# The feed-forward part of a decoder step by seven block products instead of eight, with the norm applied ahead of them

## The chip, the cores and the metric

The kernel runs on one core of a Trainium2 chip. Times are device microseconds (us) from the first to the last instruction of one execution. TensorE (PE) multiplies matrices; VectorE (DVE), ScalarE (ACT) and GpSimd (POOL) work element by element; SyncE (SP) issues most DMA transfers.

## The reference, cut to what matters

There are 1024 prompt tokens and 8 sampled ones, 1032 rows in all, of width 1024. The part that changes, with the part behind it:

```
x  = x + (sigmoid(ga) * za + sigmoid(gb) * zb) @ w_o
a, b = split(rms_norm(x, norm_ffn) @ w_up, 2)       # w_up: 1024 x 5632
a  = causal_dwconv3(a, ffn_buf)                     # along the tokens
x  = x + (gelu(a) * b) @ w_down                     # w_down: 2816 x 1024
x  = x + sigmoid(rms_norm(x, norm_ple) @ w_ple_gate) * (p @ w_ple)   # p: 256 wide
y  = rms_norm(x, norm_final)
```

All data are float32, and so are the outputs (y, the last conv inputs and the SSM states).

## The kernel before, in words

Everything is kept transposed: features on the 128 partitions, the T = 1032 tokens along the free axis, so x is 8 tiles of 128x1032 (XT). A float32 product is made of three products in a faster format: each operand is split into a high part (a rounded copy, made by ACT) and a low part (the operand minus that copy), and hi·hi, hi·lo and lo·hi are added up in PSUM. For weights ACT writes WH (`hi`, L728) and POOL writes WL = WST − WH (`lo`, L651); for activations ACT writes the high part and DVE the low part (`split_lo` L1232, L1540). Each of the four engines and SP has its own instruction list; they meet only by semaphores, and a list is worked off strictly in order.

One output tile of a product (`product`, L1708) is k = 8 input tiles x 3 terms x 3 column chunks of 344 tokens = 72 matmuls, into one of two sets of three PSUM banks; banks 6 and 7 serve small transposes (`misc`). The stages in question:

- **w_o** (groups G_P5): 8 products of 72; DVE adds each to x (L1515), ACT squares it, POOL adds the squares (L658).
- **Feed-forward**: first w_up's tile 0 (`product_lo_last`, L2000), in whose second half the sums of squares are taken on PE (L1728). ACT takes the root, DVE inverts it (`recip`, L1304). The norm is applied after the products, when PSUM is read (L1524, L1309). Then 11 trips: four w_up tiles (two of a, two of b) and the piece of w_down for the two finished tiles of gelu(a)·b, 8 x 18 matmuls (L2026), added into XT (L1546).
- **Gate part** (groups G_P7): 8 products of 72 with w_ple_gate and 8 of 18 with w_ple (`down_out`, `last_p`) in turn, then the final norm, transposes and the output.

SP loads weights ahead (512 KB per tile of w_up, 1 MB per two tiles of w_down) whenever POOL's `lo` has freed a staging slot.

## Time and profile before

| | |
|---|---|
| time, median of 3 runs | 1572.21 us (1572.08 to 1572.91) |
| span of the profiled execution (no other time of it is on record) | 1573.7 us |
| TensorE's mean granted clock | 0.998 of full |
| busy: PE / DVE / ACT / POOL | 98% / 46% / 27% / 24% |
| matmuls | 9976 |

The profiled execution is 1.5 us above the median of the runs. A busy share is the part of the span in which an engine had an instruction in work; consecutive matmuls overlap, so one matmul's price is read from how long a run of them takes, not from the mean duration of one.

### The profile page before, as it was taken

Reading aid. Unit: us, or ns where it says so; the run is one execution under the profiler, and the core shown is the slowest. Engines: PE = TensorE matmul, PEld = TensorE weight load, DVE = VectorE, ACT = ScalarE, POOL = GpSimd, SP = SyncE. Lnnn points to the kernel's source line nnn. Section 1 sums busy time; section 2 is a strip of 40 time slices with the busy share of each in tenths; the row PEclk is TensorE's granted clock in tenths of the full one; section 3 lists DMA queues with packets and bytes.
Section 4 is the critical chain, followed back from the end, with each engine's and each line's share of the span. In section 5 each row is a group of like instructions: output and inputs, shape, how many; then the busy total and the mean of one; then the engine's idle time right before and its main releaser. Section 6 shows DMA issues by size and latency. Waiting matters only on the chain.

```text
span 1573.7 us, 23776 instructions
## 1 busy us (share of the span) xinstructions
PE 1546.7 (98%) x9976; PEld 1530.5 (97%) x9976; DVE 727.3 (46%) x783; ACT 418.8 (27%) x468; POOL 377.4 (24%) x159
## 2 busy tenths in 40 slices
PE   7999998999999999999999999999999999999998
PEld 7899998999999999999999999999999999999998
DVE  4997796233322322245353443534344353458234
ACT  6213212332323222332112021211212111145334
POOL 1121211121222124432213031221303112135141
PEclk9999999999999999999999999999999999999999
DMA  6714617432111113332111020210202021010102
GB/s 184 224 51 111 109 44 189 113 95 83 40 54 52 33 36 121 94 95 81 40 40 53 27 76 4 80 53 27 63 17 80 7 72 53 27 54 14 50 15 109
DMA packets 166500, 109.01 MB, mean 69 GB/s; under 512 B 19216, under 2 KB 158140, under 8 KB 166382
## 3 DMA queue, kind: packets, MB, share of 16 engines
q1 hardware_dynamic: 159794, 99.73, 22.8%
q10 hardware_dynamic: 6656, 8.57, 1.6%
q8 instruction: 37, 0.61, 0.2%
q14 instruction: 13, 0.11, 0.0%
HBM read 89.69 MB, written 17.51 MB: 68 GB/s over the span
## 4 chain that ended last, share of the span: by engine, by line
PE 91%; DVE 4%; DMA 2%; ACT 1%; SPq 1%; issue 1%; ACTq 0%; DVEq 0%
PE PS L1708 63%; PE PS L2026 16%; PE PS L1945 3%; PE PS L1789 2%; PE PS L2000 1%; DMA sscr<-S 1%; PE PS L1774 1%; PE PS L2130 1%; SPq L480 1%; PE PS L1898 1%; PE PS L2163 1%; PE PS L1762 1%; DMA XN<-in_x_prompt 0%; PE PS L1888 0%; DVE XT L1546 0%
## 5 line engine op out<-in xcount | busy, mean ns | idle before, releaser
L651 POOL TENSOR_TENSOR WL<-WST,WH 128x1024 fp32r<-128x1024 f32 x108 | 266.4, 2466 | 1022.1 <-ACT WH L728 1022.1
L1708 PE MATMUL PS<-XH,WH 128*128 128x344 f32 x1824 | 389.3, 322 | 2.1 <-POOL WL L651 1.5
L1708 PE MATMUL PS<-XL,WH 128*128 128x344 f32 x1824 | 387.0, 320 | 0.0
L1708 PE MATMUL PS<-XH,WL 128*128 128x344 f32 x1824 | 385.1, 319 | 0.0
L1708 PEld LDWEIGHTS PS<-XH,WH 128*128 128x128 f32 x1824 | 305.5, 188 | 3.2 <-POOL WL L651 1.8
L1708 PEld LDWEIGHTS PS<-XL,WH 128*128 128x128 f32 x1824 | 308.5, 189 | 0.0
L1708 PEld LDWEIGHTS PS<-XH,WL 128*128 128x128 f32 x1824 | 304.1, 188 | 0.0
L728 ACT ACTIVATE WH<-WST 128x1024 fp32r<-128x1024 f32 x108 | 110.2, 1021 | 311.8 <-PE PS L1708 238.1
L1546 DVE TENSOR_TENSOR XT<-PS,XT 128x1032 f32<-128x1032 f32 x88 | 108.2, 1230 | 80.1 <-PE PS L2026 78.4
L2026 PE MATMUL PS<-GH,DHW 128*128 128x344 f32 x516 | 110.3, 322 | 0.8 <-DVE XT L1546 0.7
L2026 PE MATMUL PS<-GL,DHW 128*128 128x344 f32 x516 | 109.0, 319 | 0.0
L2026 PE MATMUL PS<-GH,DLW 128*128 128x344 f32 x516 | 108.9, 319 | 0.0
L728 ACT ACTIVATE GH<-TC 128x1032 fp32r<-128x1032 f32 (+1 forms) x24 | 23.9, 994 | 269.6 <-DVE TC L1538 266.5
L1524 DVE TENSOR_TENSOR TA<-PS,RS 128x1032 f32<-128x1032 f32 x22 | 27.1, 1232 | 133.8 <-PE PS L1708 133.8
L2026 PEld LDWEIGHTS PS<-GH,DHW 128*128 128x128 f32 x516 | 86.0, 188 | 1.8 <-DVE XT L1546 1.8
L1309 DVE TENSOR_TENSOR TC<-PS,RS 128x1032 f32<-128x1032 f32 x21 | 25.9, 1233 | 133.0 <-PE PS L1708 133.0
L2026 PEld LDWEIGHTS PS<-GL,DHW 128*128 128x128 f32 x516 | 86.5, 188 | 0.0
L2026 PEld LDWEIGHTS PS<-GH,DLW 128*128 128x128 f32 x516 | 86.0, 188 | 0.0
L728 ACT ACTIVATE TB<-TB 128x1032 f32<-128x1032 f32 x22 | 23.5, 1067 | 124.0 <-DVE TB L1411 124.0
L728 ACT ACTIVATE TB<-TA,KV 128x1032 f32<-128x1032 f32 x22 | 27.6, 1255 | 103.2 <-DVE LAST L1526 103.2
L697 POOL TENSOR_TENSOR DLW<-DST,DHW 128x2048 fp32r<-128x2048 f32 x11 | 50.7, 4613 | 0.0
L728 ACT ACTIVATE XH<-XT,KV 128x384 fp32r<-128x384 f32 (+3 forms) x40 | 30.2, 805 | 76.5 <-DVE XT L1515 65.1
(338 smaller groups left out, 1920.2 us busy)
## 6 DMA issues: line engine op xcount, KB each, us to landing
WST<-in_w_up SPq DMA_DIRECT2D x44, 512.0 KB, 3.9
WST<-in_w_in SPq DMA_DIRECT2D x32, 512.0 KB, 4.7
DST<-in_w_down SPq DMA_DIRECT2D x11, 1024.0 KB, 5.0
xscr<-XT SPq DMA_DIRECT2D x1, 4128.0 KB, 15.9
WST<-in_w_o SPq DMA_DIRECT2D x8, 512.0 KB, 4.5
WST<-in_w_ple_gate SPq DMA_DIRECT2D x8, 512.0 KB, 4.5
out_y_prompt<-OUTT SPq DMA_DIRECT2D x8, 512.0 KB, 3.2
XN<-in_x_prompt ACTq DMA_DIRECT2D x6, 512.0 KB, 9.0
```

What stands on the lines that cost most here:

```text
L480: sp.dma_start(rows, sscr[q, two * NS:(two + 1) * NS, :, c, :]).then_inc(s_sc[q], 16)
L651: nc.gpsimd.tensor_tensor(WL[:, w], WST[:, slot, 0:tiles * P], WH[:, w].bitcast(F32), ALU.subtract).then_inc(s_wl, 1)
L697: nc.gpsimd.tensor_tensor(DLW[:, :], DST[:, :, :].rearrange("p f n -> p (f n)"), DHW[:, :].bitcast(F32), ALU.subtract).then_inc(s_dl, 1)
L728: copy = lambda o, i, f=ACT.Copy, **k: nc.scalar.activation(o, i, f, **k)
L1309: tt(v3(o), set3(n), v3(RS[:, :]), ALU.mult).then_inc(s_ev, 1)
L1524: tt(v3(TA[:, :]), set3(n), v3(RS[:, :]), ALU.mult).then_inc(s_ev, 1)
L1546: tt(xm, set3(n + m), xm, ALU.add).then_inc(s_ev, 1)
L1708: last = mm(PS[:, 3 * (n % 2) + c, 0:TN], ww[:, w], xx[:, cols], start=(k == 0 and r == 0), stop=(k == ks - 1 and r == 2))
L1762: last = tr(xbank(t, half)[:, m * P:m * P + w], src, IDN[0:w, 0:w])
L1789: last = mm(PS[:, 3 * (n % 2) + c, 0:UCOL[c + 1] - UCOL[c]], ww[:, ws], xx[:, k * T + UCOL[c]:k * T + UCOL[c + 1]], start=(k == 0 and r == ...
L1945: last = mm(PS[:, 3 * (n % 2) + c, 0:TN], ww[:, w], x[:, c * TN:(c + 1) * TN], start=(k == 0 and r == 0), stop=(k == CT - 1 and r == 2))
L2026: last = mm(PS[:, 3 * (n % 2) + c, 0:TN], ww[:, w], xx[:, k * T + c * TN:k * T + (c + 1) * TN], start=(k == 0 and r == 0), stop=(k == 1 an ...
```

## The change

Both feed-forward products are now done by a seven-product scheme for 2x2 blocks (Winograd's form of Strassen's). The tokens are cut into two halves of HT = 516, the width into two halves of four tiles (KH = 4), and w_up's columns into the a and the b half, so an output tile of a and its partner of b come out of seven products of 4 x 3 x 2 = 24 matmuls of 258 columns. w_down is cut likewise (KD = 11 tiles of 2816, 512 of 1024 columns): seven products of 11 steps, each step 4 x 3 x 2 = 24 matmuls of 258 columns.

What this brings along:

- The activations of w_up need four sums (S1 to S4) of blocks of the normalised x, so x is normalised before (`x_norm`): ACT takes the root of the sums on all partitions, DVE inverts it as before, then multiplies all 8 tiles of x; x itself is stored to memory (x2scr) and loaded again for the second product.
- The weights need four sums per tile f (`w_sum`, POOL), and in the second product one sum per step in five of the seven (`dn_sum`, POOL).
- gelu(a)·b is stored per tile (gscr) and loaded again in block form; in five of the seven products DVE adds two blocks of it (`dn_sum`).
- The second product has one result of 4 x 2 banks, all eight of PSUM; each result is added to or subtracted from one or two blocks of x (`dn_evict`).
- The w_ple products stand between w_o and w_up (`p_product`), are copied out by ACT, stored (pscr) and loaded again in the gate part. The five transposes of p stand between w_o's products.

The core of the diff (ellipses mark what is left out):

```
+UP_SLOT = (6, 4, 0, 2)
+UP_RUN = (0, 1, 2, 0, 3, 2, 3)
+X_A11, X_S2, X_S3, X_A12, X_S1, X_A22, X_S4 = range(7)
+NU, NA, NW = 7 * FT, 4, 7
+DN_BANK = (4, 2, 6, 0)
+DN_A = ((A11,), (A11, A12, 1), (A12, A22, -1), (A22,), (A11, A22, 1), (A21, A22, 1), (A21, A11, -1))
+DN_W = (((0, 1), (1, 1), -1), ((1, 1),), ((1, 0), (1, 1), 1), ((1, 0), (0, 0), -1),
+        ((0, 0), (1, 1), 1), ((0, 0),), ((0, 0), (0, 1), 1))
+DN_C = (((A12, 1), (A22, 1)), ((A11, -1), (A12, 1)), ((A11, 1),), ((A11, 1), (A21, 1)),
+        ((A11, 1), (A22, 1)), ((A21, 1), (A22, -1)), ((A22, 1),))
...
SP
+            w_load(0)
+            w_load(1)
+            sp.wait_ge(s_gs, 16 * KD)
+            sp.wait_ge(s_up, 7 * (FT - 1) + 1)
+            g_load(A11, 0, 4, s_ga[0])
+            g_load(A11, 4, 8, s_ga[1])
+            w_load(2)
+            w_load(3)
...
+            for s in range(4, ND):
+                w_load(s)
+                if s == 6:
+                    g_store(FT - 1)
+                    sp.wait_ge(s_gs, 16 * FT)
+                    sp.wait_ge(s_up, 7 * FT)
+                if 6 <= s < 10:
+                    g_load(A12, 3 * (s - 6), min(3 * (s - 5), KD), s_gb)
+                if s == 10:
+                    sp.dma_start(XT[:, :].rearrange("p (m t) -> p m t", t=T), x2scr.rearrange("m p t -> p m t")).then_inc(s_x2l, 16)
...
POOL
+            for f in range(1, FT):
+                up_lo(f, 0)
+                w_sum(f, 0)
+                w_sum(f, 1)
+                up_lo(f, 1)
+                w_sum(f, 2)
+                up_lo(f, 2)
+                up_lo(f, 3)
+                up_lo(f, 4)
+                w_sum(f, 3)
+                up_lo(f, 5)
+                up_lo(f, 6)
...
+            dn_sum(0)
+            for s in range(ND):
+                if s + 1 < ND:
+                    dn_sum(s + 1)
+                dn_lo(s)
...
ACT
+            for m in range(DT):
+                if m + 1 < DT:
+                    hi(G_P5 + m + 1, (m + 1) % 2, N_P5 + m)
+                act.wait_ge(s_ev, N_P5 + m + 1)
+                act.wait_ge(s_acc, m + 1)
+                copy(TC[:, :], tile(XT, m), ACT.Square).then_inc(s_sq, 1)
...
+                for k in {3: (0, 1), 4: (2, 3), 5: (4,)}.get(m, ()):
+                    p_hi(k)
...
+            p_evict(2)
+            for k in range(KH):
+                act.wait_ge(s_nx, k + 1)
+                x_hi(X_A11, k)
+            p_evict(3)
...
+            def dn_hi(s):
+                if s < NW:
+                    act.wait_ge(s_up, 7 * (FT - 1) + s + 1)
+                else:
+                    step_done(act, s - NW)
...
+            def dn_ahi(s):
+                i, k = divmod(s, KD)
+                if s >= NA:
+                    step_done(act, s - NA)
...
+            for s in range(NA - 1, ND + NA - 1):
+                if NW <= s + 4 < ND:
+                    dn_hi(s + 4)
+                if s < ND:
+                    dn_ahi(s)
...
DVE
+            for m in range(KH):
+                x_norm(m)
+            for k in range(KH):
+                x_lo(X_A11, k, k)
+            for m in range(KH, DT):
+                x_norm(m)
+            for k in range(KH):
+                x_s3(k)
+                x_s2(k)
+                if k:
+                    x_lo(X_S2, k - 1, 2 * KH + k - 1)
...
+            dn_sum(3)
+            for s in range(3, ND):
+                dn_sum(s + 1)
+                dn_lo(s)
+                if s % KD == 2 and s > KD:
+                    dn_evict(s // KD - 1)
...
PE
+            for m in range(DT):
+                group(G_P5 + m)
+                product(N_P5 + m, N_P5 + m, (m % 2) * D, DT, TH, TL, lambda k: pe.wait_ge(s_tl, k + 2))
...
+                for k in {2: (0, 1), 3: (2, 3), 4: (4,)}.get(m, ()):
+                    transpose_p(k)
...
+            def up_product(f, idx):
+
+                pe.wait_ge(s_wlu, 7 * f + idx + 1)
...
+                for k in range(KH):
...
+                    w = slice(k * P, (k + 1) * P)
+                    for r, (lo, xx) in enumerate(((0, xh), (0, xl), (1, xh))):
+                        for c in range(2):
+                            last = mm(PS[:, b + c, 0:HN], WR[:, idx, lo, w], xx[:, k * HT + c * HN:k * HT + (c + 1) * HN],
...
+            def dn_step(s):
+
+                i, k = divmod(s, KD)
+                pe.wait_ge(s_wlu, NU + s + 1)
+                pe.wait_ge(s_xcd, 4 * KH + s + 1)
+                for p in range(4):
+                    if k == 0:
+                        if i:
+                            pe.wait_ge(s_ud, 5 * FT + 4 * (i - 1) + p + 1)
...
```

In words, what the lists say there. `w_load(s)` waits until POOL's low part of step s − 4 is made; `dn_hi` and `dn_lo` are the high and low part of a step's weights (128x512), `dn_ahi` and DVE's `dn_lo` those of its activations (128x516). In DVE's list the tile-wise work of w_up stands as `second`, `third`, `b_late`, `a_late`, `b_early` (each PSUM plus one SBUF operand, 128x516), the convolution and `gated` (gelu times b); in the last tile f = 21 the activations of steps 0 to 2 are woven in, the low part of step 1 ahead of the convolution and that of step 2 ahead of `gated`. In ACT's list, in that last tile, the high weights of steps 0 to 6, the convolution's first tap and gelu stand in turn.

## Rows read from the trace of the kernel before

**Rows 1.** Page, part 1: busy us, share of the span, instructions.

```profile
PE 1546.7 (98%) x9976; PEld 1530.5 (97%) x9976; DVE 727.3 (46%) x783; ACT 418.8 (27%) x468; POOL 377.4 (24%) x159
```

**Rows 2.** Windows: busy us (and count) by engine, PE clock, DMA share, GB/s.

```profile
700.00:1400.00 700.00, 700.00 (x4443) 699.73 (x4442) 304.01 (x271) 133.82 (x120) 158.25 (x53) 1.00 0.16 47
```

**Rows 3.** Chain that ended last, from w_up's end: start, us, what, count.

```profile
1381.75 0.87 PE PS L2069 x8
1382.62 11.38 PE PS L1708 x72
...
1431.88 9.66 PE PS L2000 x60
...
1498.73 11.37 PE PS L1708 x72
1510.11 2.83 PE PS L2026 x18
...
1554.01 2.90 PE PS L2130 x24
```

**Rows 4.** Timeline of PE, end of w_o and sums of squares.

```profile
674.74 0.63 PE L2000 MATMUL PS<-XH,WH 128*128 128x344 f32 x3
...
684.16 1.90 PE L1728 MATMUL PS<-RS,ONES 128*128 128x344 f32 x6
685.64 0.58 PE L2000 MATMUL PS<-XL,WH 128*128 128x344 f32 x1
```

**Rows 5.** Groups by line and shape: busy us, mean ns, idle before.

```profile
L651 POOL TENSOR_TENSOR WL<-WST,WH 128x512 fp32r<-128x512 f32 x8 | 10.3, 1291 | 33.9 <-ACT WH L728 33.9
L1304 DVE RECIPROCAL RS<-RS 128x1032 f32<-128x1032 f32 x1 | 6.6, 6603 | 8.1 <-ACT RS L728 8.1
L1571 DVE TENSOR_TENSOR PL<-PS,PH 128x512 fp32r<-128x512 f32 x4 | 2.6, 684 | 2.0 <-ACT PH L728 2.0
L728 ACT ACTIVATE WH<-WST 128x512 fp32r<-128x512 f32 x8 | 5.1, 632 | 21.7 <-PE PS L1945 15.4 <-DMA WST<-in_w_out_a 5.8 <-ACT SC L728 0.5
L728 ACT ACTIVATE TC<-XT 128x1032 f32 x8 | 8.4, 1051 | 0.0
L728 ACT ACTIVATE RS<-PS,EP 128x1032 f32<-128x1032 f32 x1 | 1.1, 1125 | 5.2 <-PE PS L1728 5.2
```

**Rows 6.** Timelines of DVE and POOL, w_o stage, then end of feed-forward.

```profile
675.05 1.23 DVE L1515 TENSOR_TENSOR XT<-PS,TB 128x1032 f32 x1 [7.20 <-PE PS L1708]
677.91 1.29 DVE L1232 SCALAR_TENSOR_TENSOR XL<-XT,KV,XH  x1 [1.63 <-ACT XH L728]
...
1420.32 1.22 DVE L1546 TENSOR_TENSOR XT<-PS,XT 128x1032 f32<-128x1032 f32 x1
1435.24 8.08 DVE L1232 SCALAR_TENSOR_TENSOR XL<-XT,KV,XH 128x1032 fp32r<-128x1032 f32 x4
...
1419.45 3.23 POOL L714 TENSOR_TENSOR RS<-RS,TB 128x1032 f32<-128x1032 f32 x1
1434.01 2.44 POOL L714 TENSOR_TENSOR RS<-RS,TC 128x1032 f32<-128x1032 f32 x1 [0.93 <-ACT TC L728]
1437.55 3.48 POOL L714 TENSOR_TENSOR RS<-RS,TA 128x1032 f32<-128x1032 f32 x1 [1.09 <-ACT TA L728]
```

**Rows 7.** DMA issues: count, KB each, median us to landing.

```profile
uscr<-TA ACTq DMA_DIRECT2D x2, 512.0 KB, 4.7
...
TA<-yscr SPq DMA_DIRECT2D x32, 0.5 KB, 1.9
```

**Rows 8.** Windows around PE's one long wait, columns as in rows 2.

```profile
46.00:48.00 2.00, 2.00 (x18) 2.00 (x18) 1.97 (x3) 0.00 (x0) 1.52 (x1) 1.00 1.01 394
48.00:50.00 2.00, 0.40 (x4) 0.19 (x2) 1.90 (x5) 1.48 (x2) 0.37 (x1) 1.00 1.02 392
52.00:54.00 2.00, 2.00 (x8) 2.00 (x8) 1.97 (x5) 0.00 (x0) 0.00 (x0) 0.50 1.04 390
```

**Rows 9.** Waits of PE: us in total, times, longest.

```profile
PE PS L1789 <- DVE TA L1251: 3.3, 1, 3.3
```

More of the change, by code:

```diff
@@ new lines, in _ @@
+            p_evict(0)
+            up_hi(0, 0)
+            p_evict(1)
+            act.wait_ge(s_nm, 1)
+            copy(v3(RS[:, :]), set3(0), ACT.Sqrt, bias=EP[:, :], scale=1.0 / D).then_inc(s_rt, 1)
+            up_hi(0, 1)
+            up_hi(0, 2)
+            p_evict(2)
+            for k in range(KH):
+                act.wait_ge(s_nx, k + 1)
+                x_hi(X_A11, k)
+            p_evict(3)
+            up_hi(0, 3)
+            up_hi(0, 4)
+            p_evict(4)
+            up_hi(0, 5)
@@ new lines, in _ @@
+            for k in range(KH):
+                x_hi(X_A22, k)
+            up_hi(1, 0)
+            up_hi(1, 1)
+            act.wait_ge(s_xcd, 3 * KH)
+            act.wait_ge(s_sx, 3 * KH)
+            for k in range(KH):
+                x_hi(X_S4, k)
+            for f in range(FT):
+                nxt = (lambda idx: up_hi(f + 1, idx)) if f + 1 < FT else dn_hi
+                if f:
+                    first_copy(f)
+                    nxt(0)
+                    nxt(1)
+                nxt(2)
+                first_quarter(f)
+                nxt(3)
+                nxt(4)
+                if f == FT - 1:
+                    dn_ahi(0)
+                nxt(5)
+                conv_tap(f)
+                if f == FT - 1:
+                    dn_ahi(1)
+                    dn_ahi(2)
+                nxt(6)
+                gelu(f)
@@ new lines, in _ @@
+            for s in range(NA - 1, ND + NA - 1):
[3 more added lines that the diff above has]
+                    dn_ahi(s)
+                if s >= 6 * KD + 2 and early:
+                    if len(early) == 8:
+                        act.wait_ge(s_ud, 5 * FT + 24)
+                    early.pop(0)()
+            for q in range(4):
+                y_square(4 + q, KH + q, 0, 1)
+            hi(G_P7, 0, None)
+            hi(G_P7 + 1, 1, None)
@@ L1227, in _ @@
             rs_evict(1)
-            def split_lo(count, xt, m, gain):
-                dve.wait_ge(s_xh, count + 1)
-                stt(tile(XL, m), xt, gain, tile(XH, m).bitcast(F32), ALU.mult, ALU.subtract).then_inc(s_xl, 1)
             def evict_u(q):
@@ new lines, in _ @@
+            third(0)
+            for k in range(KH):
+                x_lo(X_S4, k, 6 * KH + k)
+            for f in range(FT):
+                if f:
+                    second(f)
+                    third(f)
+                b_late(f)
+                if f == FT - 1:
+                    dn_lo(0)
+                a_late(f)
+                b_early(f)
+                if f == FT - 1:
+                    dn_lo(1)
+                conv_a(f)
+                if f == FT - 1:
+                    dn_lo(2)
+                gated(f)
@@ new lines, in _, with gate_product @@
+            first_gate()
+            def gate_product(m, ready):
+                group(G_P7 + m)
+                if m == 1:
+                    pe.wait_ge(s_rt, 2)
+                else:
+                    pe.wait_ge(s_ev, N_P7 + m - 1)
+                for k in range(DT):
+                    ready(k)
+                    w = slice((m % 2) * D + k * P, (m % 2) * D + (k + 1) * P)
+                    for r, (ww, xx) in enumerate(((WH, YH), (WH, YL), (WL, YH))):
+                        for c in range(NCH):
+                            last = mm(PS[:, 3 * gate_set(m) + c, 0:TN], ww[:, w], xx[:, k * T + c * TN:k * T + (c + 1) * TN],
+                                      start=(k == 0 and r == 0), stop=(k == DT - 1 and r == 2))
+                last.then_inc(s_po, 1)
```

1003 lines of the change are left out of this document (589 added, 414 removed).

## The prediction

> **What bounds the kernel now.** I read the shares first: TensorE (PE) is busy 98% of the span [rows 1], and in the window from 700 to 1400 us, which is nearly all feed-forward, 700.0 of 700 us at full clock, while DVE works 43%, POOL 23%, and the DMA engines are used at 0.16 [rows 2]. After the first 10 us the list of PE's waits has a single one of over 3 us [rows 9]. So what PE doesn't have to multiply is gained, and what the change adds elsewhere is free only as long as PE never waits for it. The chain that ended last gives the prices: 72 matmuls of 344 columns take 11.37 us, 157.9 ns each; 24 of 264 columns, each with its own weights, take 2.90 us, 120.8 ns [rows 3]. The line through both gives 118.0 ns for 258 columns. For the rest the question is how the other engines share SBUF, and for that the timelines of DVE and POOL stand side by side [rows 6].
>
> **The matmuls.** Before: w_up 44 x 72 = 3168, w_down 88 x 18 = 1584, at 157.9 ns 750.3 us. After: 22 x 7 x 24 = 3696 and 77 x 24 = 1848 of 258 columns, at 118.0 ns 436.1 and 218.1 us. That is 96 us less if nothing waits.
>
> Sum against the profiled span: from w_o's last matmul (674.74 [rows 4]) to the first of the gate part (1431.88 [rows 3]) pass 757.1 us; 1573.7 − 757.1 = 816.6 stays. The w_ple products (8 x 2.83 us) leave the gate part and come back ahead of w_up: zero. Added: p's transposes in w_o, 2.0 (0.87 for two, five in all [rows 3]); sums of squares twice as many as the three in 1.48 us [rows 4], 3.0; the last eviction ahead of the gate part, 0.8; and 436.1 + 218.1. In all 1476.6 us and no wait. The losses follow.
>
> **Loss 1, transposes of p among w_o's products.** The third waits until DVE has emptied the bank of the first, and that work stands in ACT's and DVE's lists behind the tile that just ended: eviction 1.23, square 1.05, copy 0.6, low part 0.68 [rows 5, 6], 3.6 us in which PE has nothing queued but the transposes. The same once more after the next product: 7.3 us. Nothing covers it. Bounds 5 and 8.
>
> **Loss 2, the norm.** Before, the 6.60 us of the reciprocal [rows 5] ran beside PE's matmuls. Now x is multiplied by it first. With 0 at the end of w_o: two w_ple products, sums, root: 9.9; reciprocal: 16.5; four x_norm at 1.2: 21.3; and ACT's copy that frees a PSUM set for the sixth w_ple product stands behind the four high parts, so that it ends at 23.1. PE could have gone on at 17.1: 6 us. w_up's second product needs S2 of all tiles: from 23.9 on DVE has four x_norm, eight sums and four low parts (4 x 1.11 + 12 x 0.56 = 11.2 us), POOL twelve operations of 1.29 (15.5). Side by side PE would wait 0.4 us for it. But DVE operations on two SBUF operands and POOL operations shut each other out: four low parts took 8.08 us where one alone takes 1.29, and POOL 3.48 instead of 2.4 us; an operation that reads PSUM (1.22) passed unhindered [rows 6]. Taking out POOL's two stays, one low part holds the port (8.08 − 1.21 − 2.44)/4 = 1.11 us; half the columns, 0.56. In turn, 11.2 + 15.5 us end at 50.6, and PE waits 14 us; with the low parts of S1 and A22 later the same way 5 more. So 8 us side by side, 25 in turn; by rows 6 nearer to turn: 23.
>
> **w_up, tiles 1 to 21.** One takes 168 x 118.0 = 19.8 us on PE. POOL has 11 x 1.29 = 14.2, DVE on two SBUF operands 3.8 (two convolution taps, gelu times b): 18.0 in turn, under 19.8. The tightest wait is that of product 3 for ACT's copy of product 0, which stands behind gelu: I find 2 us to spare. Zero; to +1 us a tile if POOL falls behind.
>
> **Loss 3, the turn to w_down.** In SP's list step 7's weights stand behind the last store of gelu·b, its landing and three block loads, and in ACT's list the high weights of step 7 stand ahead of the high activations of step 3. With 0 at w_up's end: last gelu·b 10.5 (ACT: high weights of step 5, tap; DVE: low part of step 1, two taps; gelu; product); its store lands about 4 us later (4.7 for 512 KB [rows 7]); five loads of 0.26 MB at 390 GB/s [rows 8] and 1.9 us [rows 7]: 20; sum 1.29, two ACT copies 0.63 each, low part 0.7 [rows 5]: step 3 begins at 23.2 instead of 8.5. Then x is loaded (4.2 MB, 10.8 us) ahead of step 11's weights, for which step 7 waits likewise: 43.4 instead of 35.8. The first product ends at 55 to 56 instead of 31: 25 us. Bounds: 12 if the store and the first weights come early, 35 at 274 GB/s. The Trainium skill (SBUF — State Buffer, § Summary: rules for kernel authors) gives about 358 GB/s for memory to SBUF; the windows show 390 to 394. By that figure the 9 MB here would take 2 us longer; the rows decide.
>
> **Loss 4, boundaries in w_down.** All eight banks hold one result, so the next product waits until DVE has added it to x. That addition stands behind DVE's low part of three steps later, ACT's copy for which stands behind a weight copy that waits for the product's very last matmul. So after the end: 0.63 + 0.63 + 0.7, then per output tile two additions of 0.62 (between half of 1.22 [rows 6] and 0.68 [rows 5]): the first step of the next product ends 7.9 instead of 2.8 us later. Five boundaries at 5.05, one with a single target at 2.8: 28 us. Bounds 20 and 32.
>
> **Loss 5, the port in w_down.** Per step PE needs 24 x 118.0 = 2.83 us. POOL needs 1.29 per operation, DVE 0.56: with sums of weights and of activations (products 2, 4, 6, counted from 0) 2 x 1.29 + 2 x 0.56 = 3.70; with sums of weights alone (0, 3) 3.14; of activations alone (1, 5) 2.41. POOL works up to seven steps ahead and gains at each boundary. Between two boundaries PE needs 36.3 us (after the single target 34.0). POOL is held 8.6 us of them (6.3) and then has 19 operations to do for products 2 and 3, 17 for 1 and 5, 12 for 4; DVE 20 (product 3: 13). That is 41.7, 44.3, 38.1, 35.3 and 41.7 us for products 1 to 5: 5.4 + 8.0 + 4.1 + 0 + 5.4, in all 23 us. Bounds: 0 if working ahead hides it; 34 if an operation holds the port for its full time (0.70 for DVE). The Trainium skill (SBUF — State Buffer, § Who interferes with whom) says the lock is kept for the whole instruction: by that the loss would be the 34, 11 more than by the rows, which show 1.11 of 1.29 us.
>
> **Loss 6, the clock.** After PE's wait of 3.3 us its clock stood at 0.50 in the window 52 to 54 [rows 8, 9]: 1.2 instead of 2.4 GHz, which costs some 1.7 us of work each time. I count twelve waits of that length: two in w_o, two at the norm, two at the turn, six boundaries. About half cost nothing, since PE waits again: 9. Bounds 0 and 20.
>
> **Sum.** 7.3 + 23 + 25 + 28 + 23 + 9 = 115 of losses against a gain of 97: 1476.6 + 115.3 = 1592 us in the profile's terms. The span profiled lies 1.5 us above the median of the runs, less than any bound here, so I leave it.
>
> **Rivals.**
> - *Working ahead hides the port* (faster). If weights and activations are ready early enough that DVE and POOL seldom meet, loss 5 is 0 and loss 2 is 8: 1592 − 23 − 15 = 1554. It decides once the losses fall under 94 us. For it: buffers of seven and four steps, and a share of DVE and POOL that sums to 66% now [rows 2]. Against it: in w_down both have work at every moment, and both lists wait for the same matmuls. 0.24.
> - *The turn is cheap* (about the same). If the store and the weights come early enough that PE waits only for x, loss 3 is 12 and the clock falls twice less: 1592 − 13 − 4 = 1575. Against it stand the lists. 0.09.
> - *Everything in full* (slower still): the port held for the full time, the clock low at each boundary: 1592 + 11 + 11 = 1614. For it: the short stretches of matmuls between additions at a boundary. 0.15.
> - *Matmuls of 258 columns are no cheaper*, because something per matmul, such as loading weights, sets the pace: 5544 x 157.9 = 875 us, 221 more. Against it: 264 columns at 120.8 ns with new weights each [rows 3]. 0.02.
>
> The forecast has 0.50. This kernel's runs differ by 0.05%, so 0.2% (3.1 us) can be told from no change. Faster: the first rival and some of the second, 0.26; the same 0.08; slower 0.66. Range 1550 to 1622: the low end takes in the first rival, the high end the third with the turn at its upper bound less some of the rest.
>
> **What would show it.** Shares of waits on PE: a few us each after w_o's fourth and fifth product, some 25 between the w_ple products and w_up's tile 1, a wait of 10 us or more ahead of step 3 of w_down, six of 3 to 4 us for DVE's additions to XT. DVE's low parts in w_down well over 0.7 us on average, POOL's operations over 1.29. PE's clock under 1.0 in the slices after two thirds of the span. w_up's tiles 1 to 21 at 19.8 us each. Wrong it is above all if w_down takes under 275 us from its first to its last matmul (I expect 300), or if w_up's tiles take more than 20 us.

## The result, and the profile after

The changed kernel takes 1646.06 us (median of 4 runs, 1644.16 to 1648.37) against 1572.14 before: 1.0466 times as long, 95% interval 1.0451 to 1.0481. The forecast was 1592 us with a range to 1622; the sign was right, the size 54 us short. The profiled execution of the changed kernel has a span of 1644.3 us.

Page of the kernel after, part 1 and TensorE's clock from part 2 (before: [rows 1]):

```profile
PE 1504.5 (91%) x10774; PEld 1480.7 (90%) x10774; DVE 841.9 (51%) x950; ACT 543.7 (33%) x773; POOL 750.5 (46%) x487
...
PEclk9999999999999998978999999999987999999998
```

PE has 42 us less to do, by its busy time, and the span is 71 us longer: PE now waits. POOL's busy time has doubled. The clock dips where PE starts and stops: in the 16th slice (p's transposes in w_o), the 18th and 19th (the norm), the 30th and 31st (the turn to w_down) and the last.

Windows of the kernel after, columns as in [rows 2]:

```profile
700.00:1400.00 700.00, 612.58 (x4836) 605.86 (x4834) 358.92 (x373) 234.55 (x372) 483.20 (x345) 0.94 0.34 111
...
722.00:767.00 45.00, 25.91 (x166) 24.59 (x165) 32.05 (x29) 17.31 (x30) 36.72 (x25) 0.74 0.15 48
767.00:1207.00 440.00, 430.73 (x3529) 427.63 (x3529) 182.49 (x229) 147.97 (x226) 300.46 (x225) 1.00 0.25 78
1207.00:1282.00 75.00, 39.28 (x269) 38.26 (x268) 26.79 (x29) 20.13 (x33) 33.41 (x26) 0.77 0.70 259
1282.00:1514.00 232.00, 201.41 (x1584) 199.71 (x1584) 193.99 (x167) 81.70 (x134) 163.73 (x103) 0.93 0.40 130
1514.00:1644.30 130.30, 117.35 (x770) 113.92 (x769) 61.97 (x56) 60.97 (x79) 37.67 (x14) 0.95 0.28 93
```

The stretches are w_up's first tile, tiles 1 to 21, the turn with w_down's first product, products 1 to 6, and the gate part. Only in w_up's tiles 1 to 21 (767 to 1207 us) is PE busy for 98% of the time, and there too it waits a little in most tiles, as the list of its waits shows. Waits of PE in the kernel after, us in total, times, longest (before there was one of note, [rows 9]):

```profile
PE PS L2468 <- DVE XT L1940: 34.2, 6, 8.1
PE PS L2468 <- DVE AR L1929: 18.1, 2, 11.5
PE PS L2468 <- issue: 13.6, 1, 13.6
PE PS L2444 <- DVE TC L1883: 10.1, 1, 10.1
PE PS L2444 <- ACT UUP L946: 9.3, 17, 0.6
PE PS L2444 <- DVE XCL L1850: 8.5, 3, 4.3
...
PE PS L2397 <- ACT TC L946: 5.9, 1, 5.9
PE PS L2555 <- ACT TC L946: 3.9, 1, 3.9
PE PS L2367 <- DVE PL L1826: 3.7, 1, 3.7
PE PS L2370 <- DVE PL L1826: 3.7, 1, 3.7
```

L2444 is w_up, L2468 w_down, L2397 the w_ple products, L2367 and L2370 the transposes of p; "issue" means that the profile shows nothing that PE waited for. The forecast's stretches against the trace, in us (the first two end where the next one's first matmul starts, those of w_up and w_down with their own last matmul):

| stretch | forecast | measured | more |
|---|---|---|---|
| to w_o's end | 684.0 | 686.9 | 2.9 |
| w_ple products, sums, norm, w_up's tile 0 | 68.5 | 80.4 | 11.9 |
| w_up's tiles 1 to 21 | 416.3 | 440.0 | 23.7 |
| turn and w_down | 294.1 | 306.8 | 12.7 |
| gate part to the end | 120.0 | 130.2 | 10.2 |
| clock, not placed | 9 | in the rows above | −9 |
| sum | 1592 | 1644.3 | 52 |

### The profile page after: what moved, and what is told of

It is laid out like the page before. It is cut to its first block, busy times and chain, and to the rows that moved or that the text cites. A ratio compares the mean times of both kernels' runs of the same rounds, so it can differ in the third digit from the quotient of the medians.

```text
span 1644.3 us, 26071 instructions
## 1 busy us (share of the span) xinstructions
PE 1504.5 (91%) x10774; PEld 1480.7 (90%) x10774; DVE 841.9 (51%) x950; ACT 543.7 (33%) x773; POOL 750.5 (46%) x487
## 4 chain that ended last, share of the span: by engine, by line
PE 49%; POOL 16%; DVE 12%; issue 9%; ACT 7%; DMA 5%; SPq 2%; ACTq 0%; DVEq 0%; POOLq 0%
PE PS L2092 27%; POOL WR L876 6%; PE PS L2468 6%; POOL TS L872 6%; PE PS L2509 4%; DVE AR L1929 3%; PE PS L2323 2%; ACT WR L946 2%; PE PS L2444 2%; DMA RW<-in_w_down 2%; ACT TB L946 2%; DVE TB L1723 2%; PE PS L2167 2%; POOL TS L918 2%; POOL WR L924 1%
## 5 line engine op out<-in xcount | busy, mean ns | idle before, releaser
L2444 PE MATMUL PS<-XCH,WR 128*128 128x258 f32 x2464 | 406.5, 286 | 28.4 <-DVE TC L1883 10.1
L2444 PEld LDWEIGHTS PS<-XCH,WR 128*128 128x128 f32 x2464 | 345.4, 192 | 32.8 <-issue 27.1
L2468 PE MATMUL PS<-AR,WR 128*128 128x258 f32 x1848 | 240.3, 295 | 66.3 <-DVE XT L1940 34.2
L2468 PEld LDWEIGHTS PS<-AR,WR 128*128 128x128 f32 x1848 | 237.7, 202 | 68.9 <-issue 49.3
L2444 PE MATMUL PS<-XCL,WR 128*128 128x258 f32 x1232 | 252.0, 286 | 0.0
L2444 PEld LDWEIGHTS PS<-XCL,WR 128*128 128x128 f32 x1232 | 193.3, 191 | 0.0
L2092 PE MATMUL PS<-XH,WH 128*128 128x344 f32 x672 | 143.9, 322 | 1.9 <-POOL WL L818 1.3
L2092 PE MATMUL PS<-XL,WH 128*128 128x344 f32 x672 | 142.6, 320 | 0.0
L2092 PE MATMUL PS<-XH,WL 128*128 128x344 f32 x672 | 141.9, 319 | 0.0
L876 POOL TENSOR_TENSOR WR<-TS,WR 128x512 fp32r<-128x512 f32 x88 | 115.4, 1312 | 54.7 <-ACT WR L946 54.7
L2092 PEld LDWEIGHTS PS<-XL,WH 128*128 128x128 f32 x672 | 113.6, 189 | 0.0
L924 POOL TENSOR_TENSOR WR<-TS,WR 128x512 fp32r<-128x512 f32 x55 | 85.5, 1556 | 20.9 <-ACT WR L946 20.9
```

The source lines that it names most:

```text
L876: nc.gpsimd.tensor_tensor(WR[:, idx, 1, :], up_raw(f, idx), WR[:, idx, 0, :].bitcast(F32), ALU.subtract).then_inc(s_wlu, 1)
L924: nc.gpsimd.tensor_tensor(WR[:, s % NW, 1, :], raw, WR[:, s % NW, 0, :].bitcast(F32), ALU.subtract).then_inc(s_wlu, 1)
L2092: last = mm(PS[:, 3 * (n % 2) + c, 0:TN], ww[:, w], xx[:, cols], start=(k == 0 and r == 0), stop=(k == ks - 1 and r == 2))
L2444: last = mm(PS[:, b + c, 0:HN], WR[:, idx, lo, w], xx[:, k * HT + c * HN:k * HT + (c + 1) * HN], start=(first and k == 0 and r == 0), stop ...
L2468: last = mm(PS[:, DN_BANK[p] + c, 0:HN], WR[:, s % NW, lo, p * P:(p + 1) * P], AR[s % NA][:, xl, c * HN:(c + 1) * HN], start=(k == 0 and r ...
```

## The experiments

Each run is the changed kernel with the edit named, timed beside the kernel before on the same chip. All ratios are to the kernel before; the changed kernel's is 1.0466, and a difference of 0.002 in the ratio is about 3 us, and the intervals reach 0.0013 to 0.0025 to either side.

### Is it the order of the lists?

A first theory was that each excess is a wait made by an engine's list, where an instruction stands behind one that is late for another reason, and that another order gives it back.

**e1, e2: the turn.** In SP's list:

```
-            w_load(0)
-            w_load(1)
+            for s in range(4):
+                w_load(s)
+            g_store(FT - 2)
             sp.wait_ge(s_gs, 16 * KD)
...
-            w_load(2)
-            w_load(3)
```

> Only the order of SP's list changes: the weights of w_down's steps 0 to 3 are asked for ahead of the store of tile 20 and of the blocks of A11. Theory 'lists' (a wait arises where an instruction stands in its engine's list behind one that is late for another reason): POOL's sum for step 2 no longer waits for its weights, ACT reaches the high activations of step 0 early, and the 13.6 us of idle time ahead of w_down's first step fall to under 2 us; the last tile's convolution, which stood behind them on DVE, comes as much earlier, so that the waits at steps 3 and 7 stay as they are: 1646 - 12 to 14 = 1632 to 1634 us. Rival 'memory' (the turn is bound by the megabytes that must come in): the wait goes over to step 3, which grows from 11.5 to about 24 us, and the time stays at 1644 to 1647 us.

Measured 1641.38 us, ratio 1.0430 (1.0412 to 1.0448): 5 us, a third of what was expected. The idle time ahead of step 0 fell from 13.6 to 7.2 us; the waits at steps 3 and 7 stayed. The second edit keeps x and the last store out of the way as well:

```
-                if s == 6:
+                if s == 9:
                     g_store(FT - 1)
                     sp.wait_ge(s_gs, 16 * FT)
-                    sp.wait_ge(s_up, 7 * FT)
...
-                if s == 10:
+                if s == 7:
+                    sp.wait_ge(s_up, 7 * FT)
                     sp.dma_start(XT[:, :].rearrange("p (m t) -> p m t", t=T), x2scr.rearrange("m p t -> p m t")).then_inc(s_x2l, 16)
```

> The edit of the run with the first weights, and in SP's list x is asked for right behind step 7's weights and the last store of gelu times b with its block loads goes behind the weights of step 9 instead of step 6. Theory 'lists': steps 3 and 7 no longer wait for that store (11.5 and about 8 us with the slow steps behind them), so 20 to 25 us go beyond the run with the first weights alone: 1607 to 1614 us; the first product ends about 33 us after its start. Rival 'memory': weights, x and blocks are 9 MB in a row at some 390 GB/s, so the waits move to other steps of the first product: under 8 us gained, 1625 us or more.

Measured 1632.05 us, ratio 1.0369 (1.0349 to 1.0389). That is 9 us beyond e1, where 20 to 25 were expected. The waits on activations in w_down fell from 18.1 to 7.1 us, and 7.1 us stayed ahead of step 0. POOL and SP in that run, start, us, what:

```profile
1214.14 1.26 POOL L919 TENSOR_TENSOR TS<-RW 128x512 f32<-128x512 f32 x1 [7.80 <-DMA RW<-in_w_down]
...
1200.63 5.81 SPq L731 DMA_DIRECT2D GP<-gscr  x11
1206.48 10.97 SPq L725 DMA_DIRECT2D RW<-in_w_down  x8
```

POOL waits 7.80 us for the weights of step 4, which SP asked for only behind all eleven blocks of A11. ACT takes the high weights of step 4 ahead of the activations of step 0, so PE's first step waits for step 4's weights.

**e3: tile 0.**

```
             up_hi(1, 0)
-            up_hi(1, 1)
             act.wait_ge(s_xcd, 3 * KH)
             act.wait_ge(s_sx, 3 * KH)
             for k in range(KH):
                 x_hi(X_S4, k)
+            first_quarter(0)
+            up_hi(1, 1)
```

> Only ACT's list in w_up's first tile: the high parts of S4 and the first eviction to TA go ahead of the high weights of tile 1's second product, for which ACT waits 11.7 us for POOL. Theory 'lists': PE's wait of 10.1 us for the second half of b in tile 0 falls under 2 us, and the stretch at half clock behind it goes or moves: tile 0 takes 34 to 36 us instead of 45.7, in all 1646 - 10 to 12 = 1634 to 1636 us. Rival 'port' (DVE's and POOL's operations on two SBUF operands in turn set the pace of the tile, in whatever order): the wait returns within tile 0 or tile 1, and the time stays within 3 us of 1646.

Measured 1646.64 us, ratio 1.0464 (1.0446 to 1.0481): nothing. The 10.1 us are gone from tile 0, and tile 1 waits 7.8 us instead. Waits of PE in that run:

```profile
PE PS L2446 <- ACT UUP L946: 17.3, 18, 7.8
```

**e4: the copy of a tile's first product.** 

```
                 if f:
-                    first_copy(f)
                     nxt(0)
...
                 nxt(6)
+                if f + 1 < FT:
+                    first_copy(f + 1)
                 gelu(f)
```

> Only ACT's list in w_up: the copy of a tile's first product goes ahead of the gelu of the tile before. Theory 'lists': the 0.55 us that PE waits for this copy in 17 tiles go, and tiles 5 to 21 take 20.35 us as tiles 1 to 4 do, not 21.1: 17 x 0.75 = 12.8 us, 1633 us. Rival 'port': gelu and all that follows on DVE comes later by as much, and DVE and POOL, in turn, need about the tile's time, so that PE waits elsewhere: gain under 4 us, 1642 us or more. A tile of 20.35 is 121.1 ns per matmul; if tiles fall to 19.8 us the forecast's price of 118.0 ns holds after all.

Measured 1646.63 us, ratio 1.0467 (1.0450 to 1.0485): nothing. Tiles 5 to 7 took 20.35 us, from tile 8 on 21.1 again, and PE's waits were now for the other copy, to TA. So PE only catches up with something else, which turns at 21.1 us. With e3 this suggested the second theory.

### A loop without PE

Timeline of ACT, DVE, POOL and PE in the kernel after, one tile of w_up:

```profile
1004.07 1.07 ACT L946 ACTIVATE TB<-TB 128x1032 f32<-128x1032 f32 x1 [3.33 <-DVE TB L1723]
...
1005.52 0.62 ACT L946 ACTIVATE WR<-WU 128x512 fp32r<-128x512 f32 x1
1010.33 0.64 ACT L946 ACTIVATE WR<-TS 128x512 fp32r<-128x512 f32 x1 [4.19 <-POOL TS L872]
1013.67 0.63 ACT L946 ACTIVATE WR<-TS 128x512 fp32r<-128x512 f32 x1 [2.71 <-POOL TS L872]
...
1019.53 0.63 ACT L946 ACTIVATE WR<-TS 128x512 fp32r<-128x512 f32 x1 [3.70 <-POOL TS L872]
1020.07 1.24 ACT L946 ACTIVATE TB<-TA,KV 128x1032 f32<-128x1032 f32 x1
...
1021.34 0.23 DVE L1720 SCALAR_TENSOR_TENSOR TB<-CB,KV,TB 128x8 f32<-128x8 f32 x1 [3.01 <-ACT TB L946]
...
1022.80 1.14 DVE L1722 SCALAR_TENSOR_TENSOR TB<-CB,KV,TB 128x8 f32<-128x8 f32 x1
...
1006.22 1.34 POOL L876 TENSOR_TENSOR WR<-WU,WR 128x512 fp32r<-128x512 f32 x1 [3.40 <-ACT WR L946]
...
1021.91 2.01 POOL L876 TENSOR_TENSOR WR<-WU,WR 128x512 fp32r<-128x512 f32 x1 [0.37 <-ACT WR L946]
...
1005.76 0.47 PE L2444 MATMUL PS<-XCH,WR 128*128 128x258 f32 x2 [0.54 <-ACT UUP L946]
...
1026.87 0.48 PE L2444 MATMUL PS<-XCH,WR 128*128 128x258 f32 x2 [0.56 <-ACT UUP L946]
```

Read it as a circle: gelu (1004.07), the next tile's first high weights (1005.52), for which POOL has idled 3.40 us; POOL's low part and sums, on which ACT's next high weights wait (4.19, 2.71, 3.70 us); the tap (1020.07); DVE's convolution, in which an operation of 8 columns takes 1.14 us and ends with POOL's of 1021.91; gelu. One turn is 21.1 us, and PE, with 20.35, meets it every 21.11 us (1005.76 and 1026.87). e8 takes POOL's 3.40 us out of the circle:

```
                 nxt(6)
+                if f + 2 < FT:
+                    up_hi(f + 2, 0)
                 gelu(f)
```

(and the same call is left out behind gelu).

> Only ACT's list in w_up: the high weights of the next tile's first product go ahead of the gelu, so that POOL can begin on the next tile while DVE is still at the convolution. Theory 'loop' (new, after the copy moved and PE's wait only changed its place: in w_up the pace is set by a loop ACT, POOL, ACT, DVE, ACT that closes without PE and takes 21.07 us a turn; POOL idles 3.4 us in each turn, behind gelu): the 3.4 us leave the loop, it falls under PE's 20.35 us, and all of tiles 5 to 21 take 20.35: 1646 - 12 to 13 = 1633 to 1634 us. Rival 'port': POOL now works while DVE convolves, both on two SBUF operands, and they lengthen one another by what was saved: tiles of 20.9 to 21.3 us, 1643 to 1647 us.

Measured 1631.45 us, ratio 1.0375 (1.0355 to 1.0394): 14.6 us. Tiles 1 to 21 take 20.35 us each, not the 20.9 to 21.3 of the rival, and PE has no wait for ACT in w_up any more: 12.8 us, and the other 2 lie ahead of step 0, which waits 11.5 us instead of 13.6. That this loop sets the pace of tiles 5 to 21 is shown; its members are read from the lines above. With tile 0's order added:

> The edit of the run with the next tile's high weights first, and with it the order of ACT's list in tile 0, which alone gave nothing. Theory 'loop': that edit gave nothing alone since the loop's phase was set by POOL at the start of tile 1 and not by PE; with a loop shorter than PE's tile the 10 us of tile 0 are kept: 20 to 24 us under the changed kernel, 1622 to 1626 us, with a wait of some us left in tile 1. Rival 'POOL is behind for good' (low parts of x's blocks keep it back until about 768 us in any order): only the 12 to 13 us of the other edit, 1633 us.

Measured 1632.54 us, ratio 1.0378 (1.0353 to 1.0403): the rival. Tile 0 takes 34.9 us and tile 1 30.9, with a wait of 8.9 us in it. The loop is gone here and e3's wait still comes back, so it was not the loop that undid e3: POOL is still late at the start of tile 1. In c3 below, where POOL comes to tile 1 earlier, that wait is 2.5 us.

### w_down: order or port?

Timeline of the kernel after at the boundary from product 1 to 2:

```profile
1299.83 15.76 PE L2468 MATMUL PS<-AR,WR 128*128 128x258 f32 x130
1323.64 13.53 PE L2468 MATMUL PS<-AR,WR 128*128 128x258 f32 x98 [8.05 <-DVE XT L1940]
...
1317.19 1.75 DVE L1929 TENSOR_TENSOR AR<-AT,AR 128x516 fp32r<-128x516 f32 x1
1318.98 1.64 DVE L1916 TENSOR_TENSOR AT<-GP,GP 128x516 f32<-128x516 f32 x1
1320.54 1.75 DVE L1929 TENSOR_TENSOR AR<-AT,AR 128x516 fp32r<-128x516 f32 x1
1322.22 4.89 DVE L1940 TENSOR_TENSOR XT<-XT,PS 128x516 f32<-128x516 f32 x8
...
1318.36 1.71 POOL L918 TENSOR_TENSOR TS<-RW 128x512 f32<-128x512 f32 x1
1320.03 1.71 POOL L924 TENSOR_TENSOR WR<-TS,WR 128x512 fp32r<-128x512 f32 x1
```

DVE and POOL start an operation every 1.70 us each, in step. Where only one of the two works, POOL's start every 1.22 to 1.25 us and DVE's every 0.61 us, so a pair would take 1.84 one after the other. Two pairs a step are 3.40 us, PE needs 2.88. PE's last matmuls of the product end at 1315.6; DVE is then two steps behind, does two more low parts, and begins its eight additions at 1322.22, and PE waits 8.05 us. Both explanations are in these lines: the additions stand behind low parts, and low parts are slow. The two edits apart:

```
-                if s % KD == 2 and s > KD:
+                if s % KD == 0 and s >= KD:
                     dn_evict(s // KD - 1)
...
-                if NW <= s + 4 < ND:
-                    dn_hi(s + 4)
                 if s < ND:
                     dn_ahi(s)
+                if NW <= s + 4 < ND:
+                    dn_hi(s + 4)
```

> Only w_down's lists: ACT takes the high activations of a step ahead of the high weights of four steps later, and DVE adds a product's result to x right behind the next product's first low part, not its third. Theory 'lists': the six boundaries, where a step takes 6.9 to 11.1 us and the next 4.4 to 5, fall to 4 to 5 us in all: 25 to 34 us less, 1612 to 1621 us. Theory 'in turn' (DVE's and POOL's two-operand operations never overlap, 1.70 us for one of each, 3.40 us a step against PE's 2.88 where weights and activations are both sums): the products with both kinds of sums still take 41.7 us from start to start, since DVE is 5 to 6 us behind when they end, and only the four others gain 2 to 4 us: 6 to 14 us less, 1632 to 1640 us.

Measured 1618.39 us, ratio 1.0289 (1.0272 to 1.0306): 27.7 us. Waits of PE:

```profile
PE PS L2468 <- DVE AR L1929: 22.3, 16, 8.1
...
PE PS L2468 <- DVE XT L1940: 4.5, 14, 1.0
```

The waits for the additions fell from 34.2 to 4.5 us; steps of 3.40 us now show within the products that have both kinds of sums. The edit changes ACT's order in the first product too, which takes 3.3 us less up to its last step, and in the last product 2.9 us come back. For e7 POOL's two operations take `[:, 0:8]` of their 512 columns:

> In w_down POOL's sums of weights and low weights cover 8 of 512 columns; the rest of these two tensors is left as it was, so part of the weight sums and of the weights' low parts is not computed. DVE, ACT, the DMAs and PE's matmuls stay. Theory 'in turn': DVE's low parts fall from 1.50 to 0.70 us on average and DVE is no longer behind at the boundaries, so that all products take about 37 us from start to start: products 1, 3 and 5 gain 4.2 + 2.5 + 4.2 us, and with the clock 11 to 16 us in all, 1630 to 1635 us (the forecast's loss of 23 us would make it 1623). Rival 'order alone': DVE's additions come late because of where they stand, and nothing moves: 1644 us or more.

Measured 1624.88 us, ratio 1.0330 (1.0312 to 1.0347): 21.2 us, more than the 11 to 16 expected from the boundaries. The six boundary steps take 5.7 to 6.3 us instead of 6.9 to 11.1. Both together:

> Both edits of w_down: the additions first (27.7 us less alone) and POOL's sums and low weights on 8 of 512 columns (21.2 us less alone; part of the weight sums and of the weights' low parts is not computed). If they are two losses, as the forecast had them (28 and 23 us): 1646 - 49 = 1595 to 1600 us. If each boundary's wait is one stretch that either edit shortens: 1604 to 1614 us, little under the better one of the two.

Measured 1598.51 us, ratio 1.0148 (1.0129 to 1.0166): 47.5 us, against 27.7 + 21.2 = 48.9. They are in the main two losses. Their sizes have to be read by place in the profiled executions, since each edit also acts outside the boundaries:

| us | after | e5 | e7 | both |
|---|---|---|---|---|
| first ten steps of w_down, over 2.88 a step | 25.1 | 21.8 | 23.5 | 20.9 |
| last step of product 0 to first of product 6, the same | 46.0 | 17.2 | 30.6 | 7.5 |
| rest of product 6, with the wait for the gate part | 3.8 | 6.7 | 1.1 | 1.1 |

In the second row, where losses 4 and 5 were forecast, e5 gives 28.8 us (28 forecast), e7 15.4 (23 forecast) and both 38.5. The rest of e7's 21.2 us comes at the turn (step 0 waits 12.1 us instead of 13.6, and the first row) and ahead of the gate part, where POOL is through earlier.

### Around the norm, and the rest

**e9** is e2 with the blocks of A11 in three lots between the weights:

```
             g_load(A11, 0, 4, s_ga[0])
+            w_load(4)
+            w_load(5)
...
             g_load(A11, 4, 8, s_ga[1])
+            w_load(6)
             g_load(A11, 8, KD, s_ga[2])
+            w_load(7)
+            w_load(8)
```

> Only SP's list around the turn to w_down: the weights of steps 0 to 3 ahead of the store of tile 20, the eleven blocks of A11 in three lots with the weights of steps 4 to 6 between them, x behind the weights of step 8, the last store behind those of step 9. Theory 'lists': the first run with early weights left 7.1 us ahead of step 0 since the weights of step 4 stood behind all eleven blocks, and ACT takes the high weights of step 4 ahead of the activations of step 0; here both come in time, and the later store leaves steps 3 and 7 alone: idle time ahead of step 0 under 2 us, waits in the first product under 5 us in all, 28 to 33 us under the changed kernel, 1613 to 1618 us. Rival 'memory': some 14 MB have to come in from the last tile's start to the end of the first product, 36 us at 390 GB/s, as long as there is: waits only move, at most 5 us under the 1632 of the run with the later store, 1627 us or more.

Measured 1625.53 us, ratio 1.0340 (1.0324 to 1.0356). Step 0 follows 1.4 us behind w_up, but 9.6 us of waits now stand ahead of steps 2 and 6. The time lies just under the rival's bound; whether memory or the lists hold the rest is not settled.

**e10** changes ACT's and POOL's order from w_o's end to tile 0:

```
             p_evict(2)
+            for idx in range(3, 7):
+                up_hi(0, idx)
+            p_evict(3)
+            p_evict(4)
             for k in range(KH):
                 act.wait_ge(s_nx, k + 1)
                 x_hi(X_A11, k)
```

> ACT's and POOL's lists from w_o's end to the first tile: all seven high weights of tile 0 and the copies of the fourth and fifth w_ple product go ahead of x's first high parts, the high parts of A22 and S1 ahead of those of S2 and S3; POOL takes its seven low weights in a row, while DVE does the reciprocal. Nothing else. Theory 'POOL behind' (since tile 0's order alone gave nothing, with and without the shorter loop: what counts is when POOL is through with x's low parts): POOL no longer idles 10.6 us under the reciprocal and 5.7 us ahead of S1, tile 1's first low weights start at about 740 instead of 751, and PE loses 5.9 us less among the w_ple products: 8 to 12 us less, 1634 to 1638 us. Rival 'in turn throughout': DVE's and POOL's operations fill the stretch from 711 to 750 in any order, and only some 3 us come back: 1642 us or more.

Measured 1641.64 us, ratio 1.0428 (1.0412 to 1.0443): 4.4 us, between the two. The wait among the w_ple products fell from 5.9 to 1.6 us, and the 10.1 us at the end of tile 0 are gone, but PE then waits 17.7 us for DVE's low parts, most of it for S2's, where it waited 8.5.

**e13** makes POOL's low parts of x cheaper, `tensor_copy(XCL, x)` for `XCL = x − XCH`.

> In w_up's tile 0 POOL's low parts of A12, S1 and A22 are copies of x (one SBUF operand) in place of x minus its high part (two): these three low parts are not computed. Theory 'two operands in turn': POOL's copies run beside DVE, whose sums and low parts there fall from 1.65 to 1.78 us towards 0.7, PE's three waits for S2's low parts (8.5 us) shrink, POOL is through some 8 to 14 us earlier and with it tile 1 starts: 1632 to 1638 us. Rival 'POOL's speed' (its copies take as long and shut out DVE as well): 1644 us or more.

Measured 1639.05 us, ratio 1.0412 (1.0396 to 1.0428): 7 us. Timeline of that run:

```profile
725.73 1.10 DVE L1854 TENSOR_TENSOR XT<-XT 128x516 f32<-128x516 f32 x1
726.87 0.99 DVE L1859 TENSOR_TENSOR XT<-S1T,XT 128x516 f32<-128x516 f32 x1
...
725.20 4.15 POOL L882 CAST XCL<-XT 128x516 fp32r<-128x516 f32 x4
...
742.09 2.76 POOL L882 CAST XCL<-XT 128x516 fp32r<-128x516 f32 x4
```

POOL's copies take 0.69 us each while DVE idles and 1.04 beside DVE, whose operations take 0.99 to 1.10 instead of 0.68. They get in DVE's way too; they are only shorter. My premise, that two operands on POOL's side are needed, was wrong; that the gain comes from the shorter work is the reading left. By the Trainium skill (SBUF — State Buffer, § Who interferes with whom) a DVE instruction with two SBUF inputs contends with a GpSimd instruction that reads SBUF; this run agrees.

**e11** moves the work on p in ACT's list, and in the same way `p_lo` in DVE's:

```
+                for k in {3: (0, 1), 4: (2, 3), 5: (4,)}.get(m, ()):
+                    p_hi(k)
                 act.wait_ge(s_ev, N_P5 + m + 1)
...
-                for k in {3: (0, 1), 4: (2, 3), 5: (4,)}.get(m, ()):
-                    p_hi(k)
```

> Only in w_o: ACT's copies and DVE's low parts of p go ahead of the eviction of the tile whose product runs, not behind it. Theory 'lists': the two waits of 3.7 us for the third and fifth transpose go, and some 2 to 3 us of slow clock behind them, and since all that follows starts from w_o's end, nothing takes it up again: 1636 to 1639 us. Rival 'taken up': something else of this stretch (the loads of x behind, the low weights of the next tile) sets w_o's pace once the wait is gone: 1643 us or more.

Measured 1636.43 us, ratio 1.0392 (1.0376 to 1.0408): 9.6 us, both waits gone and nothing taken up again.

**Together.** c1 has e9, e8, e5 and two changes of order at the end; c3 adds e10 and e3:

```
+            hi(G_P7, 0, None)
+            hi(G_P7 + 1, 1, None)
             for q in range(4):
                 y_square(4 + q, KH + q, 0, 1)
-            hi(G_P7, 0, None)
-            hi(G_P7 + 1, 1, None)
...
-            for c in range(2):
+            for c in range(3):
                 last_gate(c)
             square_sums(0)
```

> Together: the turn's order, the next tile's high weights first, the additions first, and at the end the gate part's first high weights ahead of the squares and all three last gate pieces ahead of the sums of squares. If the losses are apart from one another they add: 1646 - 14.6 - 27.7 (measured) - 28 to 33 (the turn) - 4 to 6 (3.6 and 3.9 us of waits at the end, partly) = 1565 to 1572 us, at or just under the kernel before. If what one gives is a part of what another gives (all wait for POOL in the end), it is 1585 us or more.

Measured 1584.15 us, ratio 1.0059 (1.0046 to 1.0073).

> The four edits together, and with them the order around the norm and in tile 0. If POOL behind was what undid tile 0's order, both now count: 8 to 18 us under the version of three edits and the tail, 1550 to 1562 us, faster than the kernel before by about 1%. If not: within 4 us of that version.

Measured 1579.37 us, ratio 1.0039 (1.0025 to 1.0053): 4.8 us by the medians for the norm and tile 0, though the two runs' ranges overlap. c1's 61.9 us are the sum of what its three main edits gave alone (20.5 + 14.6 + 27.7 = 62.8); the changes at the end gave next to nothing. The wait at L2555 fell from 3.9 to 1.0 us, but both versions have a wait of 6.2 us ahead of the gate part, longer than the 3.6 of the changed kernel: POOL's low weights now fall among DVE's additions of squares and stretch them. c4 therefore does the last addition first, puts ACT's squares behind likewise, and adds e11:

```
-            for q in range(4):
-                y_add(4 + q, 0, 1)
             dn_evict(6)
             for q in range(4):
                 y_lo(KH + q, KH + q, 0, 2)
+            for q in range(4):
+                y_add(4 + q, 0, 1)
```

> The version of four edits (1579.4 us) with the order of p's transposes too, and at the end w_down's last addition ahead of the squares on DVE, not behind four rounds of squares, since there PE waited 6.2 us for x. If losses add: 7 to 10 us for the transposes and 4 to 6 at the end, 1563 to 1568 us, 0.3 to 0.7% under the kernel before. Rival 'taken up': over 1573 us, not faster than before.

Measured 1567.29 us, ratio 0.9958 (0.9944 to 0.9971): faster than the kernel before by 0.42%, from orders alone. The end had no part in it: the 6.2 us ahead of the gate part fell to 0.8, but 4.2 us of waits came up at the sums of squares (L2128), and the gate part takes 128.4 us instead of c3's 122.8. What c4 gains over c3 lies ahead of w_down, where it is 13.7 us earlier (e11 alone gave 9.6); the 4 to 6 us expected at the end didn't come, so that the time met the expectation is partly luck. Waits of PE in that run:

```profile
PE PS L2452 <- DVE XCL L1857: 17.0, 3, 10.3
PE PS L2476 <- DVE AR L1936: 15.1, 18, 3.6
PE PS L2128 <- DVE TB L1998: 4.2, 1, 4.2
```

The largest that are left are the first tile, waiting for DVE's low parts beside POOL (17.0 us), and w_down's waits for activations (15.1), among them its steps of 3.40 us.

## Why the prediction was wrong

**The step that failed first: "w_up, tiles 1 to 21 ... 18.0 in turn, under 19.8 ... I find 2 us to spare. Zero."** I added up each engine's work and looked for the tightest single wait. The loop through ACT, POOL and DVE was never closed: its length is the sum of the hand-overs, 21.1 us, though each engine in it is idle about a third of the time or more (from 767 to 1207 us POOL is busy 300 of 440 us, DVE 182, ACT 148). It costs 17 x 0.75 = 12.8 us, which e8 gives back. The forecast's own sign of being wrong, tiles of more than 20 us, came true.

**"Step 3 begins at 23.2 instead of 8.5" (loss 3)** was right from one link on. Its chain begins with the last gelu·b at 10.5 us behind w_up's end; in the trace that product ends 22.8 us behind it (1230.28), and from there step 3 takes 13.1 us to begin where the forecast had 12.7. The 12.3 us in front of it are step 0's: it was taken to start on time and was 13.6 us late, and the last tile's work stood behind its activations in DVE's list. From step 0 on the first ten steps take 53.9 us where 28.8 would do; the 25 were forecast as waits alone, but 18.1 are waits, and 5 are matmuls at the lower clock. Timeline of the kernel after:

```profile
1211.82 1.26 POOL L918 TENSOR_TENSOR TS<-RW 128x512 f32<-128x512 f32 x1 [5.24 <-DMA RW<-in_w_down]
...
1218.05 0.63 ACT L946 ACTIVATE WR<-TS 128x512 fp32r<-128x512 f32 x1 [1.81 <-POOL TS L918]
1218.59 0.62 ACT L946 ACTIVATE AR<-GP 128x516 fp32r<-128x516 f32 x1
...
1219.24 1.72 DVE L1929 TENSOR_TENSOR AR<-GP,AR 128x516 fp32r<-128x516 f32 x1 [16.88 <-ACT AR L946]
...
1229.05 1.23 DVE L1904 TENSOR_TENSOR TC<-TC,TB 128x1032 f32<-128x1032 f32 x1 [0.53 <-ACT TB L946]
...
1221.05 10.74 PE L2468 MATMUL PS<-AR,WR 128*128 128x258 f32 x72 [13.60 <-issue]
1243.33 14.10 PE L2468 MATMUL PS<-AR,WR 128*128 128x258 f32 x96 [11.53 <-DVE AR L1929]
```

The same mechanism that I worked out for steps 3 and 7 (weights behind blocks in SP's list, high weights of four steps later ahead of the activations in ACT's) holds for step 0: POOL's sum for step 2 waits until 1211.82, its sum for step 4 ends at 1218, ACT's weights of step 4 come before the activations of step 0. e1 and e9, which change only SP's list, bring step 0's wait from 13.6 to 7.2 and 1.4 us. I didn't ask it of the first step.

**"At 118.0 ns"** was mis-sized. A tile of 168 matmuls takes 20.35 us, 121.1 ns each, a step of 24 takes 2.88, 120.0: about what 264 columns took before [rows 3]. The line through 264 and 344 columns doesn't go on below 264. It costs 11 us in tiles 1 to 21 and 4 in w_down.

**"The w_ple products ... leave the gate part and come back ahead of w_up: zero"** missed what they covered: between the last gate pieces they hid the squares of the last tile (PE waits 3.9 us at L2555 now), and ahead of the gate part PE waits 3.6 us for its first low weights where I had 0.8 in all. Most of the rest of this stretch's 10.2 us is slow clock: 4.7 us there, against some 2 before.

**Loss 6, the clock, 9 us**, was too small. Counting after 640 us the matmuls that follow one another at twice their usual distance, some 28 us are lost (8 of them from w_o's end to w_up's tile 1, 13 in the turn and w_down), against 2 before. The mean granted clock fell from 0.998 to 0.963.

**Right in the mechanism, and in size partly by luck.** Loss 1: two waits of 3.7 us, 7.3 forecast. Loss 2: I had 6 + 14 + 5 = 25 us in turn, and took 23; measured are 5.9, then 8.5 + 0.5, then 10.1 of waits, 25.0. DVE and POOL do work in turn there (DVE's 1.65 to 1.80 us against 0.69 alone), so the mechanism holds, but that the size fits is partly luck, since the last 10.1 us come by a road I hadn't seen: ACT stands 11.7 us in front of POOL's weight sum for tile 1, with x's last high parts behind it. Losses 4 and 5: 28 + 23 = 51 us forecast, 46.0 measured in that place; but 8 of the 46 are matmuls at the lower clock, which the forecast counted under loss 6, so what PE waits there is 38 us. Loss 4's size is right (e5 gives 28.8 us there), loss 5's is too large (e7 gives 15.4 for 23), and the clock, too small by 19 us, makes up for part of it. The products take 41.7, 37.7, 39.8, 37.8 and 41.7 us from start to start where loss 5 had worked out 41.7, 44.3, 38.1, 35.3 and 41.7.

**In turn, or for the full time?** Loss 5 took 1.29 us for POOL's operation and 0.56 for DVE's, 1.85 for a pair, and had 34 us, at 1.29 + 0.70 = 1.99 a pair, by the rule of the Trainium skill. For a DVE instruction with two SBUF inputs beside a GpSimd instruction that reads SBUF, the Trainium skill (SBUF — State Buffer, § Summary: rules for kernel authors) says that the second one to issue waits until the first has finished. Groups of the kernel after, answering to [rows 5]:

```profile
L918 POOL TENSOR_TENSOR TS<-RW 128x512 f32<-128x512 f32 x55 | 89.8, 1632 | 32.7 <-DMA RW<-in_w_down 32.7
...
L1929 DVE TENSOR_TENSOR AR<-AT,AR 128x516 fp32r<-128x516 f32 x55 | 82.3, 1497 | 20.0 <-ACT AR L946 20.0
```

A pair takes 1.70 us of the 1.84 that its two starts take alone, so the Trainium skill's rule is nearly met in the pairs. Both prices of the forecast were too high: they count each operation's full duration, 1.29 us for POOL, where the next one starts after 1.23. That may be a part of why the port cost less than the 23 worked out from the rows, and much less than the 34.

**The range** ended at 1622 because three terms had no upper bound in the sum (step 0, the gate part, the matmul price), the bound of tiles 1 to 21, 1 us a tile, was named and not carried into it, and "everything in full" only raised the terms that were already there.

## What to carry to other kernels

When work goes from the engine that is the bound to three others, don't compare sums of work: follow one instruction's chain around until it comes back to itself, hand-overs and in-turn operations included, and compare that with the bound engine's period. A wait that goes in one place and comes back in another, with the time unchanged (e4), can be the sign of such a loop, but it proves none: e3's wait came back as well, and stayed when the loop was gone (e8b). What shortens a loop is whatever makes the idle engine in it start earlier (e8). And ask a mechanism found for step 3 whether it holds for step 0, and of each piece of work that moves away what it was hiding.

## What the runs showed of the hardware

- POOL's plain copies slow DVE's two-operand operations, and are slowed by them, as its subtractions are (e13: 0.69 us alone, 1.04 beside DVE; DVE 0.68 and 0.99 to 1.10).
- An operation of DVE on 8 columns takes 1.14 us instead of 0.23 when one of POOL's runs on beside it: both end at 1023.9 us. One that meets only the last 0.2 us of POOL's (1021.34) takes 0.23.
- Matmuls of 258 columns, each pair with new weights, come every 120.0 to 121.1 ns, no faster than 264 columns before (120.8).
